# Five modulation steps of a two-block transformer, multiplied on VectorE and summed on TensorE

## The diff under test

Steps 4 to 8 of layer 0's modulation no longer go through TensorE's matmul with the vectors and ScalarE's copy. VectorE multiplies the slab's eight parts with each of the two vectors and accumulates, in sixteen passes a step, by the function that the later modulations use; the sums of the token stream's vector are in `mod_sums`, those of the context's in `gate_row`. TensorE then sums over partitions with `pe_side_columns`, one set of four matmuls for each vector.

```diff
 def pe_mod_step(pe, k, m, n):
-    if n < MOD_SLABS:
+    if n < MOD_SLABS and not (m == 0 and n in FIRST_SIDE):
...
     if columns_due(m, n):
-        pe_mod_columns(pe, k, m, n - 1)
+        (pe_side_columns if m == 0 and n - 1 in FIRST_SIDE else pe_mod_columns)(pe, k, m, n - 1)
...
 def act_mod_step(act, k, m, n):
-    if n < MOD_SLABS:
+    if n < MOD_SLABS and not (m == 0 and n in FIRST_SIDE):
...
 def dve_mod_step(dve, k, m, n):
     if columns_due(m, n):
         dve_mod_columns(dve, k, m, n - 1)
+    if m == 0 and n in FIRST_SIDE:
+        if n == STARTUP_SLABS:
+            dve.wait_ge(*k.ev("mod_columns", m, n - 1))
+        dve_side_sums(dve, k, m, n)
...
+FIRST_SIDE = range(STARTUP_SLABS, STARTUP_SLABS + 5)
...
 def side_sums(k, m, n, v):
 
+    if v and m == 0:
+        return k.gate_row[:, 0:SLAB_N]
```

## What the kernel has to compute

```python
for l in range(DEPTH):
    mod_x = (s_x @ w_mod[l] + b_mod[l])[:, None, :]
    mod_c = s_c @ w_mod[l] + b_mod[l]
    sh1_x, sc1_x, g1_x, sh2_x, sc2_x, g2_x = jnp.split(mod_x, 6, axis=-1)
    sh1_c, sc1_c, g1_c, sh2_c, sc2_c, g2_c = jnp.split(mod_c, 6, axis=-1)
    h_x = modulate(rms_norm(x, norm_g[l, 0]), sh1_x, sc1_x)
    h_c = modulate(rms_norm(ctx, norm_g[l, 0]), sh1_c, sc1_c)
    m_x, m_c = even_mixer(h_x, h_c, w_in[l], w_out[l], ...)   # layer 0
    ...
```

## Where the time went without the edit

| | before |
|---|---|
| median time | 3478.27 us |
| profiled execution, time | 3479.26 us |
| profiled execution, span | 3477.5 us |
| mean granted TensorE clock | 0.973 |
| TensorE matmul busy | 3234.9 us (93%) |
| VectorE busy | 1523.6 us (44%) |
| ScalarE busy | 679.5 us (20%) |
| 40 to 110 us: TensorE, VectorE, ScalarE busy | 70.00, 14.02, 14.95 us |
| 110 to 206 us: TensorE, VectorE, ScalarE busy | 95.19, 41.90, 12.66 us |

### Profiler output for the unedited kernel

The page is one execution under the profiler, slowest core; times in us unless marked ns, Lnnn a source line. Parts: engine busy times, 40 slices in busy tenths (PEclk is TensorE's granted clock), DMA queues, the critical chain, the costliest instruction groups (busy, mean ns, idle before and its releaser), DMA issues.

```text
span 3477.5 us, 40775 instructions
## 1 busy us (share of the span) xinstructions
PE 3234.9 (93%) x16668; PEld 2012.6 (58%) x16668; DVE 1523.6 (44%) x3491; ACT 679.5 (20%) x1616; POOL 214.6 (6%) x259
## 2 busy tenths in 40 slices
PE   7997979999999999789999989997899999999997
PEld 3544656846874455566884445453456656556655
DVE  1325774765765621674335631587332222121211
ACT  2203642101220011452220020261110000000001
POOL 1100000000110020000110010032000000000000
PEclk9998999999999999899999999999899999999999
DMA  8422003663653432012223422102289999999997
GB/s 340 170 116 73 1 1 121 263 245 121 248 212 151 175 131 80 37 38 73 73 97 145 193 80 80 43 1 101 103 348 427 427 427 427 427 427 427 427 427 308
DMA packets 51978, 696.42 MB, mean 200 GB/s; under 512 B 6319, under 2 KB 6858, under 8 KB 9872
## 3 DMA queue, kind: packets, MB, share of 16 engines
q1 hardware_dynamic: 49264, 686.69, 48.4%
q0 software_dynamic: 2528, 7.13, 0.7%
HBM read 691.70 MB, written 2.10 MB: 200 GB/s over the span
## 4 chain that ended last, share of the span: by engine, by line
PE 77%; DMA 9%; DVE 9%; issue 2%; ACT 2%; POOL 1%; SPq 0%; DVEq 0%; POOLq 0%; ACTq 0%
PE psum L132 73%; PE psum L135 4%; DMA slab<-in_w_up 4%; DVE stats L154 2%; ACT region L138 1%; DVE region L141 1%; DMA region<-in_w_up 1%; DMA hT<-in_w_up 1%; DMA region<-in_w_down 1%; DMA slab<-in_w_mod 1%; DMA slab<-in_w_down 1%; DMA slab<-in_w_gate 1%; DMA hT<-in_w_gate 1%; DVE region L151 1%; DVE psum L141 1%
## 5 line engine op out<-in xcount | busy, mean ns | idle before, releaser
L132 PE MATMUL psum<-slab,region 128*64 128x256 f32 (+1 forms) x3232 | 656.7, 437 | 32.9 <-DMA slab<-in_w_down 14.2
L132 PE MATMUL psum<-region 64*128 64x256 f32 (+7 forms) x2916 | 549.4, 420 | 67.1 <-ACT region L138 50.5
L132 PE MATMUL psum<-slab,hT 128*128 128x512 f32 (+2 forms) x1408 | 558.5, 553 | 1.4 <-DVE hT L148 1.4
L132 PEld LDWEIGHTS psum<-slab,region 128*64 128x64 f32 (+1 forms) x3232 | 330.7, 151 | 320.6 <-issue 211.1
L132 PEld LDWEIGHTS psum<-region 64*128 64x128 f32 (+3 forms) x2916 | 318.1, 170 | 254.3 <-issue 134.3
L138 ACT ACTIVATE region<-psum 128x256 f32<-128x256 f32 (+2 forms) x408 | 151.2, 394 | 1524.6 <-PE psum L132 1205.4
L132 PE MATMUL psum<-hT,slab 128*128 128x256 f32 (+1 forms) x1444 | 421.3, 448 | 7.3 <-DVE hT L141 6.9
L132 PEld LDWEIGHTS psum<-slab,hT 128*128 128x128 f32 x1408 | 262.5, 193 | 269.4 <-issue 264.5
L132 PEld LDWEIGHTS psum<-hT,slab 128*128 128x128 f32 x1444 | 273.5, 192 | 132.2 <-issue 94.9
L135 PE MATMUL psum<-ident,region 128*128 128x128 f32 x1176 | 186.5, 292 | 26.9 <-DVE region L151 11.5
L135 PEld LDWEIGHTS psum<-ident,region 128*128 128x128 f32 x1176 | 137.5, 149 | 116.0 <-issue 79.9
(11 more groups left out here) (252 smaller groups left out, 3102.6 us busy)
## 6 DMA issues: line engine op xcount, KB each, us to landing
slab<-in_w_mlp_out SPq DMA_DIRECT2D x40, 2048.0 KB, 8.4
slab<-in_w_gate SPq DMA_DIRECT2D x38, 2048.0 KB, 29.2
slab<-in_w_down SPq DMA_DIRECT2D x37, 2048.0 KB, 28.4
slab<-in_w_up SPq DMA_DIRECT2D x35, 2048.0 KB, 27.0
slab<-in_w_mod SPq DMA_DIRECT2D x24, 2048.0 KB, 10.4
slab<-in_w_mlp_in SPq DMA_DIRECT2D x24, 2048.0 KB, 9.4
slab<-in_w_in SPq DMA_DIRECT2D x21, 2048.0 KB, 8.3
region<-in_w_up SPq DMA_DIRECT2D x20, 2048.0 KB, 24.5
```

What stands on the lines that cost most here:

```text
L132: return self.real.matmul(out, lhsT, rhs, start=start, stop=stop) if self.real else Dry()
```

## Timing with the edit

Change in run time: +0.98%.

The changed kernel takes 3511.31 us (median of five runs, 3509.68 to 3514.82) against 3479.45 us before: ratio 1.0098, 95% interval 1.0085 to 1.0110, so 30 to 38 us slower. The profiled execution took 3511.21 us, its span is 3509.1 us, 31.6 us above the span before.

The account below looks back on a forecast made before the run. The prediction took TensorE to bound the stretch: 55.1 us of work from 75.2, plus waits of 6 and about 11, start the token projection at 147 instead of 123, 24 us later; hence 3502 us, range 3490 to 3512.

Parts of the forecast that it names:

- the three places: First layer's context projection: TensorE would wait before the key heads' transposes, the next heads' staging and the token stream's hT chunks.
- three waits: TensorE waiting for VectorE: key transposes at about 75.2 instead of 64.38 us, then 6 us, then about 11 us.
- a step costs VectorE 11.0 us: VectorE, sixteen passes a modulation step: 11.0 us for one step, 55 us in all.
- TensorE waits for the key heads behind step 4: Sums from about 61 to 72 us precede the key heads' normalising; their transposes move from 64.38 to about 75.2 us.
- the norms of x come late behind step 6's sums: VectorE's norms of x follow these sums, and ScalarE stages the next heads only after them: an estimated 6 us of waiting.
- step 8's sums delay the token stream's hT chunks by about 11 us: Sums start after TensorE makes step 7's columns and precede the chunks at 120.21: 11 us, less the few overlapping TensorE's transposes.
- TensorE's own work falls by 4.4 us: Five modulation steps leave TensorE, 9.6 us; second column sets add about 1.05 us each; net fall about 4.4 us.
- The sum, with TensorE's durations taken as they were before: Key transposes to token projection: 55.1 us of work from 75.2, plus 6, plus about 11; start at 147 instead of 123.
- nothing is given back later: Beyond the token projection's start TensorE is the limit, so the whole 24 us delay remains.

## Review

### Why the prediction was right in its way and wrong in its size

The kernel became 32 us slower, from 3479.45 to 3511.31 us (ratio 1.0098, 1.0085 to 1.0110); 24 us were forecast, 3502 us in a range from 3490 to 3512. The direction and the three places were right; the range held the result at its upper edge although a term of 10 us was missing from the sum, because three waits were put too large. The main cause is the order on VectorE: it runs its instructions in program order, and the 11 us of sums of modulation steps 4, 6 and 8 each stand there directly ahead of work that TensorE waits for: it waited 10.15, 5.36 and 8.23 us behind them. A second cause, on top, is the lower clock of TensorE's matmuls after each wait, 10.3 us. With those three steps alone on VectorE the kernel took 3513.14 us against 3480.35, ratio 1.0097, the whole loss; with steps 5 and 7 alone it took 3476.12 us, ratio 0.9990.

- **That a step costs VectorE 11.0 us.** Right: step 4's sums ran from 62.41 to 73.4 us.
- **That TensorE waits for the key heads behind step 4.** Right: it waited 10.15 us before those transposes, which came at 76.08 us where 75.2 was forecast. Without the 1.5 us by which this execution started later they would have come at 74.6.
- **That the norms of x come late behind step 6's sums, so that ScalarE stages the next heads late, 6 us.** Right: 5.36 us.
- **That step 8's sums delay the token stream's hT chunks by about 11 us.** Right in kind, too large: TensorE waited 8.23 us, because its transposes of x ran beside the sums. The forecast named this overlap and took only a few tenths off for it.
- **That TensorE's own work falls by 4.4 us.** Nearly right: 5.3 us, since a second column set costs 0.79 us from start to start and not its full duration of 1.05. Not all of it was time won: where step 4's matmuls had stood, TensorE now waited 1.70 us for VectorE. The forecast did not suffer from that, because it placed the key heads' transposes by the end of VectorE's sums.
- **The sum, with TensorE's durations taken as they were before.** This is the step that failed. Between the key heads' transposes and the token projection it counted 55.1 us of TensorE's work; measured were 62.5 (76.08 to 152.17 us, less the waits of 5.36 and 8.23). It put the start of the token projection at 147 us; it was 152.17. The sum held the waits and had no term for what follows them: after the waits the granted clock was below 1.00 (0.66 from 76.1 to 89.4 us, 0.80 from 118.4 to 138, 0.77 from 152.2 to 162), where it had been 1.00 before, so that parts of those stretches ran at 1.2 GHz. The same eight matmuls of a projection took 9.73 us instead of 7.11. Like rows added up, that is 10.3 us, 7.9 of it ahead of the token projection's start. When TensorE was given 20 us of matmuls without use to run in its waits, the kernel took 3501.17 us, ratio 1.0063, some 10 us less than with the waits empty.
- **That nothing is given back later.** Right: the traces are 32.0 us apart at the last modulation step of this layer and 31.6 us at the end.

The account of the two traces, from the first transposes to the matmuls of step 11: waits 25.4 us, lower clock 10.3 us, smaller work of TensorE -5.3 us, together the 30.5 us that were measured there to within rounding; 1.5 us more lie in the start and belong to no term. The forecast's three waits (10.8, 6 and 11 us) were too large by 4.1 us together. That error hid part of the missing clock term of 10.3 us, which is luck and not foresight.

The Trainium skill says in "PSUM — Partial Sum Buffer", section "Engine vs sequencer instructions", that the queues of ScalarE, VectorE and GpSimd are strictly first in, first out. The trace agrees: VectorE was busy for only 42.94 of the 65 us from 60 to 125 us, and TensorE still waited for it.

"TensorE: Matmul & The Clock Gate" in the Trainium skill, section "HAM oscillation — how this bites in real kernels", tells of a kernel in which a wait of TensorE throttles its clock, so that the next tile starts at the lower one. The trace agrees, with 9.73 us against 7.11 behind a wait of 10.15 us; there the cause was a wait for a transfer, here one for another engine's instructions.

### What to carry to other kernels

Idle time of an engine in a profile is not room for new work: what counts is what stands behind the new work in that engine's order, and who waits for it. Here two blocks of 11 us fitted at no cost, and three equal ones cost 33 us. When a change makes TensorE wait, add a term for the matmuls that follow at the lower granted clock: behind a wait of 10.15 us it was 4.2 us in the changed kernel and 5.8 us with one step moved, read from like rows at either level. Work taken off an engine gives time back only where that engine then has something to run: TensorE lost 1.92 us of matmuls at one place and waited 1.70 us there instead.

### What the runs showed of the hardware

- The loss to the clock behind the same wait seems to differ from one execution to another, by the mean clocks. With step 4 alone moved, the five times fell into two groups, two at 3491.4 to 3491.5 us with a mean granted clock of 0.973 and three at 3497.4 to 3499.3 us with 0.970 or 0.971; only one of the three was profiled.
- The clock also shifted the start, before the first changed instruction: the first transposes of the context stream came at 54.54 us in the kernel before and between 54.12 and 56.44 us in the five others. The 32 projection records ahead of them took 13.97 us in two of the six traces and 15.7 to 15.8 in the others. Of the 31.6 us between the spans of the kernel before and the changed one 1.5 us lie there, and they do not belong to the change: from 30 to 40 us the mean granted clock was 0.79 before and 0.69 after, and the matmuls of step 3 took 1.92 us before and 3.27 after.
- A short wait was followed both ways: 3.62 us for sixteen records of 256 columns behind 1.70 us of idle time, as before the change, but 15.68 instead of 13.98 us for 32 of 512 columns in the kernel with filled waits, behind 1.18 us of idle time and a few column sums. What decides between them stays open.
- TensorE's part of a modulation step is short for its size: sixteen matmul records of 512 columns in 1.92 us, 0.12 us for each, where the projection's sixteen of the same width take 7.11 us. The step's matmuls write 32 rows of output each, in four groups. VectorE needs 11.0 us for the same products.
